# Summing the weighed rows of a cache line: four of the eight row sums move from TensorE to GpSimd

## The chip, the cores and the metric

The kernel runs on one core of one Trainium2 chip. The metric is device time in microseconds (us), the median of three runs. A core has the engines TensorE (PE: matmuls and transposes, with its weight loads listed as PEld), VectorE (DVE), ScalarE (ACT), GpSimd (POOL) and the queues that issue DMAs (here SP's and POOL's). They run side by side, each one in its own program order, and wait for each other on semaphores.

## The reference, cut to what matters

One layer of a hybrid decoder works on 1024 prompt tokens and on 8 sample sequences, each with one new token behind 4096 cached ones. The part that the change touches is the compressed branch of the samples: the cached rows of each block of 32 tokens are weighed with a learned vector for each position and summed, and the sums are projected.

```python
def compress_blocks(rows, cmp_pos, cmp_proj):
    B, N = rows.shape[:2]
    blk = rows.reshape(B, N // CMP_BLOCK, CMP_BLOCK, 2, N_KV, HEAD_DIM)
    summ = jnp.einsum('bnlcgd,cld->bncgd', blk, cmp_pos)
    return jnp.einsum('bncgd,cde->bncge', summ, cmp_proj)
...
past_c = pool_c[layer, page_table].reshape(DB, past_len, 2, N_KV, HEAD_DIM)
blocks = jnp.concatenate([compress_blocks(past_c, cmp_pos, cmp_proj),
                          compress_blocks(jnp.pad(kvc, padw), cmp_pos, cmp_proj)], axis=1)
```

Each of the 8 sequences has 128 such blocks. A token's row has 256 numbers: keys and values, two heads, 64 each.

## The kernel before

The whole layer is one hand-ordered program. Each engine has its own list of instructions; the order of the PSUM slots, and with it the order of TensorE's work, is written out in `psum_plan`. The change lies in the prompt's attention: 136 units (`attention_units`; for each tile of 128 queries one compressed unit and then, for each of 8 heads, a selected and a window unit). In unit a TensorE issues the scores of unit a (`SC`), the transposes of the probabilities of unit a-2 (`TR`) and the products with the values of unit a-3 (`PV`). VectorE adds the bias to the scores, ScalarE takes the exponentials and copies the transposed probabilities, VectorE weighs and adds the products. The queries of the next selected units are split into a high and a low part on the way (`queries_hi` on ScalarE, `queries_lo` on VectorE, tile `qS`).

Between these units the compressed branch of the samples is fed in. Its cached rows come in 32 lines: line n holds, for sequence n % 8, eight rows of each of the 128 blocks (the n // 8-th quarter of the 32 tokens). A line is a tile of 128 partitions by 8 rows by 256 numbers, 1 MB. Three buffers hold lines in turn (`gring[n % 3]`). The steps of a line are:

- GpSimd issues an indirect DMA that gathers it (`past_line`, L1352). The buffer of line n-3 has to be free: GpSimd waits until TensorE has summed that line. In `weigh_line` of GpSimd's program the gather of line n+1 is issued, and for lines 0, 8, 16 and 24 also two DMAs (L1366) that load the position weights of the next quarter into `posB`, once VectorE has weighed the line before.
- VectorE multiplies the whole line in place by `posB` (`weigh_line` of VectorE's program, L2189; the profile shows it as L1880, A<-A 128x2048). It stands at the end of unit 2 + 3n of VectorE's program and raises the semaphore `weighted`.
- TensorE sums the eight rows and transposes the sum in one go: for keys and for values eight transposes accumulate into the same PSUM columns (key `("sT", n)`, `add_tr` at L697). They stand at the end of unit 3 + 3n of TensorE's program, behind `PV`, and ahead of the scores of the next unit.
- VectorE adds the result to the sums of the sequence (`add_line`: L2200 copies for the first quarter, later ones add), one unit later.

Other lines that the prediction speaks of: L1343 is GpSimd's subtraction `kL = kTd - kH` over 4096 columns, ahead of this stage, which waits for ScalarE's copy `kH` (L1453); L1423 and L1272 are GpSimd's memsets of `qxz` and `pblk`; L2313 is VectorE's addition of the bias to the scores. L689, L693, L697, L1453 and L1880 are lines of helpers, so that each stands for many places.

Of the kernel before, what the change touches and what calls it, by code (L numbers as in the profile page):

```python
# [12 lines left out]
ALU = mybir.AluOpType  # L13
# [8 lines left out]
DB = 8  # L22
# [18 lines left out]
ROWS = 8  # L41
# [34 lines left out]
def token_tile(i):  # L76

    return (i * P, P) if i < NT else (T, DB)
# [117 lines left out]
def hymba_step(nc, x_prompt, x_sample, cache_kv_cmp, cache_kv_sel, cache_kv_win, state_ssm_re, state_ssm_im,  # L196
# [8 lines left out]
    with ctx:  # L205
# [3 lines left out]
        def sem(name):  # L209
            return ctx.enter_context(nc.semaphore(name))  # L210
# [37 lines left out]
        def at(first, *shape):  # L248
            n = int(np.prod(shape))
            v = A[:, first:first + n]  # L250
            if len(shape) == 2:
                v = v.rearrange("p (a b) -> p a b", b=shape[1])
            elif len(shape) == 3:
                v = v.rearrange("p (a b c) -> p a b c", b=shape[1], c=shape[2])
            elif len(shape) == 4:
                v = v.rearrange("p (a b c d) -> p a b c d", b=shape[1], c=shape[2], d=shape[3])
            return v
# [23 lines left out]
        gring = [at(30848, ROWS * 256), at(4128, ROWS * 256), at(6176, ROWS * 256)]  # L281
# [160 lines left out]
        mkv_out = sem("mkv_out")  # L442
        mkv_in = sem("mkv_in")
        weighted = sem("weighted")
        qxz_zero = sem("qxz_zero")
        b_in = sem("b_in")
        c_in = sem("c_in")
# [73 lines left out]
        def full(eng, key):  # L521

            eng.wait_ge(filled, U[key] + 1)

        def read_out(eng, key):

            eng.wait_ge(emptied[U[key] % 4], U[key] // 4 + 1)
# [59 lines left out]

        split = [(("wo", m), first_wo + m) for m in range(8)] + [(item, first_ffn + n) for n, item in enumerate(ffn)]
        split_number = {n: i for i, (_, n) in enumerate(split)}
        NWO = 8  # L590

# [14 lines left out]
        def _(sp):  # L606
# [17 lines left out]
            def past_parameters():  # L624
# [10 lines left out]
                for c in range(2):  # L635
                    for h in range(2):
                        sp.dma_start(pblk[64 * h:64 * h + 64, c, 64 * h:64 * h + 64], cmp_proj[0, c]).then_inc(pos_in, 16)

            for it, (src, kt, _) in enumerate(stream):
                if it == 2:  # L640
                    state_parameters()
# [37 lines left out]
        def _(pe):  # L679
            item = [0]  # L680

            def open_(key):

                if U[key] >= 4:
                    pe.wait_ge(emptied[U[key] % 4], U[key] // 4)
                return slot(key)

            def mm(out, lhsT, rhs, start=True, stop=True):
                return nc.tensor.matmul(out, lhsT=lhsT, rhs=rhs, start=start, stop=stop, skip_group_check=True)  # L689

            def tr(out, in_):
                b, n = in_.base_partition(), in_.shape[0]
                return nc.tensor.transpose(out, in_, ident[b:b + n, b:b + n])  # L693

            def add_tr(out, in_, start, stop):

                return nc.tensor.matmul(out, lhsT=in_, rhs=ident[:, :], is_transpose=True, start=start, stop=stop,  # L697
                                        skip_group_check=True)
# [124 lines left out]
            for i in range(NT + 1):  # L823
                c0, n = token_tile(i)
# [41 lines left out]
            for q in range(4):  # L866
                s = open_(("sst", q))
                for n in range(8):
                    r = q * 8 + n
# [4 lines left out]
            def compressed_branch(key):  # L874

                if key[0] == "sT":

                    n = key[1]
                    pe.wait_ge(weighted, n + 1)
                    s = open_(key)  # L880
                    for c in range(2):
                        for r in range(ROWS):
                            ins = add_tr(s[:, c * P:(c + 1) * P], gring[n % 3][:, r * 256 + c * P:r * 256 + (c + 1) * P],
                                         r == 0, r == ROWS - 1)
                    ins.then_inc(filled, 1)
                elif key[0] == "sP":

                    b = key[1]
                    pe.wait_ge(summ_ready, b + 1)
                    s = open_(key)  # L890
                    mm(s[:, 0:P], pblk[:, 0], summ[:, b, 0:P])
                    mm(s[:, P:2 * P], summ[:, b, P:2 * P], pblk[:, 1]).then_inc(filled, 1)
                elif key == "sc":

                    read_out(pe, ("sP", DB - 1))
                    read_out(pe, ("sP", DB - 2))
                    pe.wait_ge(qz_ready, 1)
                    s = open_(key)
                    for b in range(DB):
                        ins = mm(s[0:64, 0:P], qz[:, b], kcTs[:, b], b == 0, b == DB - 1)  # L900
                    ins.then_inc(filled, 1)
                elif key == "sps":

                    pe.wait_ge(pc_ready, 1)
                    s = open_(key)
                    mm(s[0:64, 0:P], same[:, :], Pc[0:64]).then_inc(filled, 1)
                elif key == "scT":
                    s = open_(key)
                    tr(s[:, 0:64], Pc[0:64]).then_inc(filled, 1)
                elif key == "sov":  # L910
                    read_out(pe, "scT")
                    s = open_(key)
                    for b in range(DB):
                        ins = mm(s[:, b * 8:b * 8 + 8], vcs[:, b], PcT[:, b * 8:b * 8 + 8])
                    ins.then_inc(filled, 1)
                elif key == "ix1":

                    pe.wait_ge(phys_ready, 1)
                    s = open_(key)
                    tr(s[0:SLOTS, 0:64], phys[0:64, 0:SLOTS]).then_inc(filled, 1)  # L920
                elif key == "ix2":
                    read_out(pe, "ix1")
                    s = open_(key)
                    mm(s[0:SL, 0:64], spread[:, :], p15[0:SLOTS]).then_inc(filled, 1)
# [4 lines left out]
            for a in range(n_at + AHEAD + 1):  # L929
                if a < n_at:  # L930
# [9 lines left out]
                    else:  # L940

                        n = (br - 1) * NKV + h // GQ
# [24 lines left out]
                if t >= 0:  # L967
                    i, h, br, k0, nk = AT[t]
                    g = h // GQ
                    read_out(pe, ("TR", t))  # L970
                    s = open_(("PV", t))
                    if br == 0:
                        for h in range(NH):
                            g = h // GQ
# [8 lines left out]
                for key in BETWEEN.get(a, []):  # L983
                    compressed_branch(key)
# [85 lines left out]
            for n in range(2 * DB):  # L1070
                b, g = n // 2, n % 2
# [9 lines left out]
            for key, brs in (("oT0", (0, 1)), ("oT1", (2,))):  # L1081
                s = open_(key)
                for br in brs:
                    for h in range(NH):
                        g = h // GQ
# [9 lines left out]
            for m in range(8):  # L1095
                item[0] += 1
                pe.wait_ge(w_lo, m + 1)
                a, b = ("wo", m, 0), ("wo", m, 1)
# [128 lines left out]
            for it, tile in enumerate(ffn):  # L1227
                pe.wait_ge(w_lo, NWO + it + 1)
                wh, wl = wH[it % 2], wL[it % 2]
                if tile[0] != "o":  # L1230
                    a, b = tile + (0,), tile + (1,)
# [11 lines left out]
                for m in (m0, m0 + 1):  # L1243
                    a, b = ("wf", grp, m, 0), ("wf", grp, m, 1)
# [9 lines left out]
                n = len(tiles) - 1  # L1254
# [6 lines left out]
        def _(pool):  # L1261
            own = Own(pool, pool_own)
            g = nc.gpsimd
# [52 lines left out]
            for i in range(NT + 1):  # L1316
                pool.wait_ge(kv_ready, i + 1)
                if i < NT:
                    rows = slice(i * P, (i + 1) * P)
# [14 lines left out]
            def bias_rows(h):  # L1334
                pool.dma_start(hank[:, h % 2], bass.AP(bias_dram.tensor, h * VL, [[1, P], [1, T]]))\
                    .then_inc(hank_in[h % 2], 16)
# [12 lines left out]
            def past_line(n):  # L1349
                if n >= 3:  # L1350
                    full(pool, ("sT", n - 3))
                pool.indirect_dma_start(out=gring[n % 3], out_offset=None, in_=pool_c,  # L1352
                                        in_offset=bass.IndirectOffsetOnAxis(ap=pline[:, n // DB, n % DB:n % DB + 1], axis=0))\
                    .then_inc(gat[n % 3], 16)

            def weigh_line(n):

                k, b = n // DB, n % DB
                if n + 1 < 4 * DB:
                    past_line(n + 1)  # L1360
                if b == 0:

                    if k:
                        pool.wait_ge(weighted, n)
                    for c in range(2):
                        pool.dma_start(posB[:, :, c * HD:(c + 1) * HD],  # L1366
                                       bass.AP(cmp_pos.tensor, (c * CB + k * ROWS) * HD,
                                               [[0, P], [HD, ROWS], [1, HD]])).then_inc(posB_in, 16)

            for h in range(2, NH):  # L1370
                full(pool, ("bt", h - 2))
                bias_rows(h)
# [16 lines left out]
                g.affine_select(out=far[:, h], in_=BT[:, h, T - P - WIN:T - WIN], compare_op=ALU.is_gt, fill=NEG,  # L1389
                                base=0, pattern=[[1, P]], channel_multiplier=-1).then_inc(far_ready, 1)  # L1390

            for n in range(2, 4 * DB):
                weigh_line(n)


            pool_s = cache_kv_sel[0].rearrange("n (a r) c g d -> (n a) (r c g d)", r=ROWS)
# [37 lines left out]
            for i in range(NT + 1):  # L1434
                n = token_tile(i)[1]
# [1230 lines left out]
```

## Time and profile before

| what | value |
|---|---|
| median of three runs | 2234.18 us |
| the three runs | 2224.9, 2234.18, 2234.93 us |
| span of the profiled execution, first to last instruction | 2221.5 us |
| PE busy, share of the span | 2010.8 us, 91% |
| DVE busy | 954.7 us, 43% |
| ACT busy | 621.7 us, 28% |
| POOL busy | 124.7 us, 6% |

The profile gives the profiled execution by its span alone; the shortest of the three runs is 3.4 us longer than that span and the median 12.7 us. Busy time is the union of the times in which an engine executed something. Matmuls are pipelined, so that a chain of 16 lasts far less than 16 times one of them.

### The profile page before, as it was taken

What the parts mean: (1) busy time and instruction counts of PE and PEld (TensorE: products, weight loads), DVE (VectorE), ACT (ScalarE), POOL (GpSimd) and SP (SyncE); (2) the same over time, 40 slices, a digit from 0 to 9 for tenths busy, and PEclk for the clock granted to TensorE, in tenths of its full rate; (3) what the DMA queues carried; (4) which work ended last, traced back from release to release, by engine and by line L of the source; (5) the groups of instructions that cost most, each with busy time, mean ns of one, the idle gap of its engine ahead of it and who ended that gap; (6) DMA issues with size and microseconds to landing.
All of it is one profiled execution on the core that took longest, in us unless ns stands there. A gap on an engine that the chain in (4) does not pass through costs nothing. (4 is left out here: it accounts for less than half of the span.)

```text
span 2221.5 us, 29586 instructions
## 1 busy us (share of the span) xinstructions
PE 2010.8 (91%) x11972; PEld 1742.2 (78%) x11972; DVE 954.7 (43%) x2319; ACT 621.7 (28%) x1225; POOL 124.7 (6%) x204
## 2 busy tenths in 40 slices
PE   6799899777899999968989998699999999999994
PEld 5586555566788888648966776699999999999993
DVE  6937945467776555124140133422223231313236
ACT  4022211433444645332242144311111111111112
POOL 2000101211110001200001000000000000000000
PEclk8899999779998998977979798799999999999997
DMA  6050030333331007742212001011111111111102
GB/s 162 20 163 11 25 109 19 126 125 132 125 123 58 1 1 171 168 99 73 81 57 85 30 15 43 26 47 47 45 49 46 41 55 38 58 39 55 31 20 86
DMA packets 127934, 150.20 MB, mean 68 GB/s; under 512 B 12840, under 2 KB 112344, under 8 KB 121624
## 3 DMA queue, kind: packets, MB, share of 16 engines
q1 hardware_dynamic: 111592, 70.21, 10.9%
q0 software_dynamic: 14336, 72.24, 10.7%
q10 hardware_dynamic: 1872, 5.86, 0.7%
q8 instruction: 96, 1.57, 0.3%
q14 instruction: 38, 0.31, 0.0%
HBM read 140.17 MB, written 12.31 MB: 69 GB/s over the span
## 5 line engine op out<-in xcount | busy, mean ns | idle before, releaser
L689 PE MATMUL PS<-A 128*128 128x64 f32 (+15 forms) x3728 | 711.5, 348 | 31.1 <-ACT A L1453 14.3
L689 PEld LDWEIGHTS PS<-A 128*128 128x128 f32 (+4 forms) x3728 | 519.6, 193 | 212.6 <-issue 85.5
L693 PE MATMUL PS<-ident,A 128*128 128x128 f32 (+9 forms) x1512 | 242.9, 307 | 97.4 <-ACT A L1453 32.4
L1453 ACT ACTIVATE A<-PS 128x344 f32<-128x344 f32 (+17 forms) x378 | 208.7, 570 | 405.8 <-PE PS L689 342.5
L693 PEld LDWEIGHTS PS<-ident,A 128*128 128x128 f32 (+9 forms) x1512 | 192.6, 154 | 134.2 <-issue 25.1
L1880 DVE TENSOR_TENSOR A<-A 128x16 f32<-128x16 f32 (+12 forms) x273 | 215.2, 796 | 120.3 <-ACTq L1773 109.0
L689 PE MATMUL PS<-hH,wL 128*128 128x344 f32 x1056 | 224.6, 321 | 6.1 <-issue 6.1
L689 PE MATMUL PS<-hL,wH 128*128 128x344 f32 x1056 | 224.4, 321 | 0.0
L689 PE MATMUL PS<-hH,wH 128*128 128x344 f32 x1056 | 223.7, 320 | 0.0
L689 PEld LDWEIGHTS PS<-hH,wL 128*128 128x128 f32 x1056 | 177.4, 189 | 7.3 <-issue 7.3
L1453 ACT ACTIVATE A<-A,st 128x640 f32<-128x640 f32 (+9 forms) x149 | 116.7, 784 | 228.2 <-DVE st L2313 217.2
L689 PEld LDWEIGHTS PS<-hL,wH 128*128 128x128 f32 x1056 | 178.0, 189 | 0.0
L689 PEld LDWEIGHTS PS<-hH,wH 128*128 128x128 f32 x1056 | 177.3, 188 | 0.0
L1880 DVE TENSOR_TENSOR wL<-wRaw,wH 128x1024 fp32r<-128x1024 f32 (+2 forms) x76 | 82.1, 1082 | 208.7 <-ACT wH L1453 208.5
L1880 DVE TENSOR_TENSOR A<-A,PS 128x688 f32<-128x688 f32 (+2 forms) x136 | 82.4, 640 | 116.6 <-PE PS L689 113.3
L1453 ACT ACTIVATE wH<-wRaw 128x1024 fp32r<-128x1024 f32 (+2 forms) x76 | 71.7, 944 | 213.0 <-PE PS L689 213.0
L689 PE MATMUL PS<-gH,wL 128*128 128x344 f32 x528 | 114.2, 325 | 8.5 <-DVE A L1880 4.2
L689 PE MATMUL PS<-gL,wH 128*128 128x344 f32 x528 | 112.5, 321 | 0.0
L689 PE MATMUL PS<-gH,wH 128*128 128x344 f32 x528 | 111.8, 320 | 0.0
L1880 DVE TENSOR_TENSOR gRaw<-gRaw,PS 128x688 f32<-128x688 f32 (+1 forms) x44 | 28.5, 689 | 183.1 <-PE PS L689 183.1
L697 PE MATMUL PS<-ident,A 128*128 128x128 f32 x512 | 78.6, 318 | 24.1 <-DVE A L1880 24.0
L689 PEld LDWEIGHTS PS<-gH,wL 128*128 128x128 f32 x528 | 87.5, 188 | 15.0 <-issue 15.0
(277 smaller groups left out, 1887.3 us busy)
## 6 DMA issues: line engine op xcount, KB each, us to landing
wRaw<-in_ffn_wi SPq DMA_DIRECT2D x44, 512.0 KB, 3.8
wRaw<-in_ffn_wo SPq DMA_DIRECT2D x28, 384.0 KB, 3.1
A<-in_cache_mem_kv POOLq DMA_DIRECT2D x16, 512.0 KB, 7.4
A<-in_x_prompt SPq DMA_DIRECT2D x8, 512.0 KB, 7.3
A<-in_w_in SPq DMA_DIRECT2D x8, 512.0 KB, 10.6
A<-in_xkv SPq DMA_DIRECT2D x8, 512.0 KB, 4.0
A<-bias_by_distance POOLq DMA_DIRECT2D x8, 512.0 KB, 3.8
A<-out SPq DMA_DIRECT2D x16, 256.0 KB
```

The lines of the kernel that those rows point to most:

```text
L689: return nc.tensor.matmul(out, lhsT=lhsT, rhs=rhs, start=start, stop=stop, skip_group_check=True)
L693: return nc.tensor.transpose(out, in_, ident[b:b + n, b:b + n])
L697: return nc.tensor.matmul(out, lhsT=in_, rhs=ident[:, :], is_transpose=True, start=start, stop=stop, skip_group_check=True)
L1453: return a_.activation(out, in_, func, **kw)
L1880: return v.tensor_tensor(out, a, b, op)
```

## The change

GpSimd gets a step for each line, `halve_line`: it waits until VectorE has weighed the line, and adds rows 4 to 7 of it onto rows 0 to 3 in place, 1024 columns of 128 partitions, and raises a new semaphore `halved`. TensorE waits for `halved` where it waited for `weighted`, and sums four rows with four transposes for keys and four for values, 8 in place of 16 for each line. The steps of lines 0 and 1 stand behind the stores of the states and the masks (`affine_select`) in GpSimd's program; the others each stand behind `weigh_line(n)` of GpSimd's program, which issues the gather of line n+1, and ahead of `weigh_line(n + 1)`.

```diff
@@
+        halved = sem("halved")
@@ TensorE, compressed_branch
-                    pe.wait_ge(weighted, n + 1)
+                    pe.wait_ge(halved, n + 1)
                     s = open_(key)
                     for c in range(2):
-                        for r in range(ROWS):
+                        for r in range(ROWS // 2):
                             ins = add_tr(s[:, c * P:(c + 1) * P], gring[n % 3][:, r * 256 + c * P:r * 256 + (c + 1) * P],
-                                         r == 0, r == ROWS - 1)
+                                         r == 0, r == ROWS // 2 - 1)
                     ins.then_inc(filled, 1)
@@ GpSimd
+            def halve_line(n):
+
+                pool.wait_ge(weighted, n + 1)
+                rows = gring[n % 3].rearrange("p (a x) -> p a x", a=2)
+                g.tensor_tensor(rows[:, 0], rows[:, 0], rows[:, 1], ALU.add).then_inc(halved, 1)
+
@@ GpSimd, behind the affine_selects
-            for n in range(2, 4 * DB):
-                weigh_line(n)
+            for n in range(4 * DB):
+                if n >= 2:
+                    weigh_line(n)
+                halve_line(n)
```

## Rows read from the trace of the kernel before

**Rows 1.** Busy time, stretch of the 32 lines (columns: engine busy, clock, DMA share, GB/s)

```profile
431.00:723.00 292.00, 252.41 (x1796) 228.74 (x1796) 198.66 (x716) 117.20 (x315) 33.35 (x35) 0.89 0.34 111
```

**Rows 2.** Instructions of L697 (durations ns min/median/max, first and last start)

```profile
L697 PE MATMUL PS<-ident,A x512: 272/273/476, 431.1 to 723.4; 128*128 128x128 f32 x171
```

**Rows 3.** Waits in the stretch 425 to 730 (us in total, times, longest)

```profile
PE PS L697 <- DVE A L1880: 24.0, 23, 3.6
POOL A L1352 <- PE PS L697: 169.7, 21, 10.4
```

**Rows 4.** Timeline of PE: chains of lines 0, 1, 8, 12, 16, 29 and scores after

```profile
431.08 3.29 PE L697 MATMUL PS<-ident,A 128*128 128x128 f32 x16
...
439.06 3.67 PE L697 MATMUL PS<-ident,A 128*128 128x128 f32 x16 [1.09 <-DVE A L1880]
442.38 0.46 PE L689 MATMUL PS<-kL,qS 128*128 128x128 f32 x1
...
503.87 3.67 PE L697 MATMUL PS<-ident,A 128*128 128x128 f32 x16 [3.65 <-DVE A L1880]
...
537.87 1.97 PE L697 MATMUL PS<-ident,A 128*128 128x128 f32 x16 [0.69 <-DVE A L1880]
539.60 0.42 PE L689 MATMUL PS<-kL,qS 128*128 128x384 f32 x1
...
571.05 3.27 PE L697 MATMUL PS<-ident,A 128*128 128x128 f32 x16 [2.65 <-DVE A L1880]
...
700.15 3.54 PE L697 MATMUL PS<-ident,A 128*128 128x128 f32 x16
```

**Rows 5.** Timeline of DVE: weighing of lines 0, 8, 12, 29, and work behind it

```profile
426.11 2.28 DVE L1880 TENSOR_TENSOR A<-A 128x2048 f32<-128x2048 f32 x1
...
501.52 2.29 DVE L1880 TENSOR_TENSOR A<-A 128x2048 f32<-128x2048 f32 x1 [2.66 <-DMA A<-in_cmp_pos]
...
535.53 2.28 DVE L1880 TENSOR_TENSOR A<-A 128x2048 f32<-128x2048 f32 x1
537.85 0.29 DVE L1880 TENSOR_TENSOR qS<-A,qS 64x128 fp32r<-64x128 f32 x1
...
540.23 0.56 DVE L2313 CUSTOM_DVE_ANT_0 A<-PS,A 128x384 f32<-128x384 f32 x1 [1.04 <-PE PS L689]
...
695.97 2.28 DVE L1880 TENSOR_TENSOR A<-A 128x2048 f32<-128x2048 f32 x1
```

**Rows 6.** Timeline of ACT and POOL ahead of the stage: copy and subtraction

```profile
359.06 3.62 ACT L1453 ACTIVATE kH<-kTd 128x4096 fp32r<-128x4096 f32 x1
...
362.76 8.91 POOL L1343 TENSOR_TENSOR kL<-kTd,kH 128x4096 fp32r<-128x4096 f32 x1 [60.60 <-ACT kH L1453]
```

**Rows 7.** Groups of POOL instructions: two memsets (busy us, mean ns)

```profile
L1423 POOL MEMSET A<- 128x1024 f32 x1 | 1.0, 951 | 143.7 <-PE PS L689 143.7
...
L1272 POOL MEMSET pblk<- 128x256 f32 x1 | 0.3, 301 | 0.0
```

**Rows 8.** Timeline of POOL around the weighing of line 7

```profile
489.17 0.94 POOL L1352 DMA_INDIRECT A<-in_cache_kv_cmp,pline  x1 [10.52 <-PE PS L689]
494.17 1.91 POOL L1366 DMA_DIRECT2D A<-in_cmp_pos  x2 [4.07 <-DVE A L1880]
496.38 1.01 POOL L1352 DMA_INDIRECT A<-in_cache_kv_cmp,pline  x1 [0.30 <-PE PS L693]
```

**Rows 9.** DMA issues, 493 to 503, then 406 to 412 (median us to landing)

```profile
A<-in_cmp_pos POOLq DMA_DIRECT2D x2, 256.0 KB, 5.3
...
A<-in_cmp_pos POOLq DMA_DIRECT2D x2, 256.0 KB, 8.1
```

**Rows 10.** Busy time, chain to chain, lines 8, 12, 16 (columns as Rows 1)

```profile
503.87:512.76 8.89, 7.39 (x40) 6.97 (x40) 5.35 (x22) 3.12 (x11) 0.99 (x1) 0.72 0.34 118
537.87:545.81 7.94, 6.82 (x50) 5.74 (x50) 6.11 (x24) 3.56 (x10) 0.94 (x1) 1.00 0.38 134
571.05:581.17 10.12, 9.76 (x66) 8.76 (x66) 7.32 (x28) 4.10 (x10) 0.99 (x1) 0.87 0.30 105
```

## The prediction

> **What bounds the kernel now.** I first read the busy times of the stretch in which the 32 lines are summed [rows 1]: of 292 us TensorE is busy for 252, VectorE for 199, GpSimd for 33. By shares alone TensorE is the engine to relieve and GpSimd has room. Next, the instructions that the change halves [rows 2]: 512 transposes, 16 for each line. Then the waits [rows 3]: TensorE waited 23 times, 24.0 us in all, ahead of these very transposes, and the releaser is VectorE's weighing of the line. That is the reading that decides: the summing stands behind the weighing, and the new addition goes between the two.
>
> The timeline shows how tight this is. Line 12 is weighed from 535.53 for 2.28 us, so until 537.81 [rows 5], and its first transpose starts at 537.87 [rows 4], 0.06 us later. I went through all 32 chains in this way: in 27 or 28 of them the chain starts within 0.1 us of the end of the weighing, in those without a recorded wait too, because there TensorE's previous products end at about the same moment. Only the chains of lines 0 and 29 (and, by less, of 17 and 30) start clearly later. So TensorE has no slack ahead of the chain that an extra step could use.
>
> Behind the chain there is none either. The next scores follow the chain in TensorE's program (539.60 for line 12 [rows 4]), and VectorE, done with its work for the unit before, waits 1.04 us for them until 540.23 [rows 5]. From there bias, exponential, transposes and products of two units lead to the next weighing. Weighing, chain, scores and the next weighing are one loop, and what is put into it lengthens it.
>
> **The addition.** The trace has one GpSimd operation of this kind: the subtraction of two SBUF tiles, 4096 columns in 8.91 us [rows 6]. A fixed part of 0.08 us comes from the two memsets, 951 ns for 1024 columns and 301 ns for 256 [rows 7]: (951 - 301) / 768 = 0.85 ns for a column, which leaves 84 ns. So 1024 columns take 0.08 + (8.91 - 0.08) / 4 = 2.29 us. Bounds: not under the 0.95 us of a memset of that size, which reads nothing; above, 0.29 us more if VectorE's subtraction for `qS`, which starts 0.04 us behind the weighing [rows 5], holds it up, so 2.58 us. I take 2.29, as the subtraction is by far the nearest row. GpSimd started 0.08 us after the copy that it waited for (359.06 + 3.62 = 362.68, start 362.76 [rows 6]). The chain then starts 0.08 + 2.29 + 0.06 = 2.43 us behind the weighing where it was 0.06: 2.37 us later.
>
> Here a page bears on it. The Trainium skill, SBUF — State Buffer, section Who interferes with whom, says that a VectorE instruction with two SBUF inputs and a GpSimd instruction that reads SBUF exclude each other for the whole of whichever starts first. No row of this trace has such a pair at once: during the long subtraction VectorE read one input from PSUM. By that rule the `qS` subtraction would hold the addition up in some half of the lines, about 4 us in all, and the sum below would be 73 instead of 69.
>
> **The transposes that go.** At the full clock, 16 transposes occupy TensorE's order for 539.60 - 537.87 = 1.73 us, at half the clock for 442.38 - 439.06 = 3.32 us [rows 4]; eight fewer save 0.87 and 1.66 us. The new semaphore and VectorE's instructions cost nothing more: VectorE still raises the same semaphore at the same point.
>
> **Line by line.** A chain at the full clock (19 lines: 9 to 14, 17 to 22, 24 to 28, 30, 31) moves by 2.37 - 0.87 = +1.50 us, 28.5 in all. Chains at half the clock (lines 1 to 6 and 8, seven like the row at 439.06) move by 2.37 - 1.66 = +0.71, 5.0 in all. Line 16 was in between (its chain 3.27 us): about +0.9. Line 0 was weighed by 428.39 [rows 5] and summed only at 431.08 [rows 4], so the addition is hidden and half of the chain, 1.5 us, is won. Line 29 was weighed by 698.25 and summed at 700.15: 0.5 us late, 1.6 us saved, -1.1. Together 28.5 + 5.0 + 0.9 - 1.5 - 1.1 = 31.8 us.
>
> **What is queued behind the waiting GpSimd.** Its queue now waits for each weighing. The gather of line n+1 is issued behind the addition to line n-1 instead of behind the summing of line n-2. So it goes out later, but it still has a whole line's time, about 8 us, before it is due. That holds except at the turn of a quarter. There (lines 8, 16 and 24) the position weights are loaded as soon as line 7, 15 or 23 is weighed, and the weighing of line 8 already waits 2.66 us for them [rows 5]; so this load is on the path, and the three lines are priced by it instead of by their chain. Now the load stands behind the addition (2.37 us) and behind the gather of line 9, which went out at 489.17 before and now directly precedes it (0.94 us [rows 8]): 3.3 us later. It also lands behind that gather. The load took 5.3 us to land with the gather ahead of it long issued, and 8.1 us at the start of the stage, issued right behind gathers [rows 9]. That bounds the turn between +3.3 and +6.1 us; the new order has one gather right ahead where that start had two, so I take the middle, 4.7, three times: 14.1 us. The sum is 31.8 + 14.1 = 46 us.
>
> **The clock.** The longer wait leaves TensorE idle for 2.4 us and more ahead of each chain. Two rows show what followed such a wait: after 3.65 us the chain of line 8 ran at 1.2 GHz (3.67 us) and after 2.65 us most of line 16's (3.27 us) [rows 4]. Over the lines from these chains on, the mean grant was 0.72 for 8.89 us and 0.87 for 10.12 us, against 1.00 in line 12 [rows 10]. At half speed that is (1 - 0.72) x 2 x 8.89 = 5.0 us slow, of which half, 2.5 us, is lost, and 2.6 us slow, 1.3 lost; the mean is 1.9 us. Of the 22 chains that have the full clock now (the 19 and lines 7, 15, 23), 12 already have one of the 23 waits [rows 3] with 0.4 us or more, so that with 2.37 added they come nearest to these two rows. I price those 12: 12 x 1.9 = 23 us. Both ends are kept: none and all 22 (42 us).
>
> The Trainium skill, TensorE: Matmul & The Clock Gate, Part 1, gives the throttled state as the default, released by activity. The two rows agree with it, and by that rule more idling gives more time at 1.2 GHz; it is the third rival's direction.
>
> **Sum.** +46 + 23 = +69 us. Against the profiled execution's span of 2221.5 that is 2290; the median of the runs lies 12.7 us above that span, and on it the forecast is 2234.2 + 69 = 2303 us. Nothing later wins it back: all stages that follow stand behind these units in TensorE's order.
>
> **Rivals.**
> 1. TensorE sets the pace and the addition hides on an idle GpSimd. Then half of all chain time is won: 22 x 1.73 + 7 x 3.32 + about 9 for lines 0, 16, 29 = 70 us, half 35, so 2199 us. For it: TensorE's 252 of 292 us. Against it: 27 or 28 chains that start as their weighing ends. It decides from the point at which the addition takes less than 0.87 - 0.08 = 0.79 us; even the memset is above that. Chance 0.04.
> 2. The addition is far quicker than the subtraction, near the memset's 0.95 us. Then +0.16 x 19 - 0.63 x 7 - 3 + 3 x 2.0 = about +2 us, 2236 us. Against it: the subtraction, 2.3 times as long for a column. Chance 0.05.
> 3. The clock falls ahead of all 22 chains and the weights land as late as behind gathers (+6.1): 46 + 42 + 4 = +92, 2326 us. For it: both rows with a wait over 2.6 us. Against it: half the lines would wait only 2.4 to 2.6. Chance 0.15.
> 4. The clock holds, as idle moments are spread anyway: +46, 2280 us. For it: line 12 kept the full clock with its wait of 0.69 us [rows 4]. Chance 0.20.
>
> The forecast itself has 0.56. The range takes rivals 3 and 4 in with their bounds: from 2280 less 10 (the lower bound at the turns, a slightly quicker addition) to 2326 plus 4: 2270 to 2330 us. A change of 0.5% (11 us) is about what a measurement can tell here, as the three runs themselves differ by 0.45%. Faster by more has rival 1's 0.04, within it rival 2's 0.05, slower 0.91.
>
> **What would show it.** In the profile of the changed kernel: 32 GpSimd additions of about 2.3 us, each started within 0.1 us of the end of a weighing; TensorE's wait ahead of L697 at about 32 x 2.5 = 80 us instead of 24, with GpSimd as releaser; chains of 0.9 or 1.7 us; the load of the position weights issued some 3.3 us later behind its weighing, VectorE's wait for it up from 2.66 us; a granted clock under 0.89 in the stretch, which is some 360 us instead of 292. The prediction is wrong if additions take under 1 us, if chains no longer start as the step before them ends, or if VectorE's weighing moves ahead of TensorE by enough to hide the addition.

## The result, and the profile after

The changed kernel takes 2307.14 us (median of four runs, 2298.17 to 2310.93). The kernel before took 2230.66 us beside it (four runs, 2224.9 to 2234.93). The ratio is 1.0348, with a 95% interval of 1.0323 to 1.0373: 76 us slower. The forecast was 2303 us in a range of 2270 to 2330.

The loss lies in the stretch of the 32 lines. From the start of the first weighing to the end of the last it took 721.63 - 426.11 = 295.5 us before and 798.97 - 427.54 = 371.4 us after, 75.9 us more. The two profiled spans (2221.5 and 2307.2) differ by 10 us more than that. These 10 us lie outside the stretch, in work that the change doesn't touch, and are of the size by which runs of one kernel differ.

Busy times of the stretch from the first chain to the end of the last (columns as in [rows 1], which they answer):

```profile
432.42:802.85 370.43, 266.17 (x1545) 243.98 (x1545) 243.02 (x718) 118.87 (x318) 108.22 (x66) 0.72 0.26 87
```

The stretch went from 292 to 370 us. TensorE has 256 transposes fewer and is nevertheless busy for longer, because its granted clock fell from 0.89 to 0.72. GpSimd is busy for 108 us in place of 33, VectorE for 243 in place of 199 for the same 718 instructions or so. The last difference I had not expected: 36 of these 44 us are one kind of instruction, VectorE's product with the gates, which has its own run below (e7).

GpSimd's additions (group with busy us and mean ns, idle before and releaser), and the waits of the stretch 425 to 805 that answer to [rows 3]:

```profile
L1375 POOL TENSOR_TENSOR A<-A 128x1024 f32<-128x1024 f32 x32 | 76.5, 2391 | 268.0 <-DVE A L1889 268.0
```

```profile
PE PS L698 <- POOL A L1375: 99.0, 31, 6.3
...
DVE A L1889 <- DMA A<-in_cmp_pos: 6.0, 3, 2.6
```

An addition lasts 2.39 us (2.29 in the prediction). TensorE waits for it 31 times, 99 us in all, where it waited 24 us for the weighing. (The new lines shift the numbers of helpers: L1880 is now L1889, L697 is L698, L689 is L690, L693 is L694.)

Line 19 in the timeline of the changed kernel:

```profile
637.69 2.28 DVE L1889 TENSOR_TENSOR A<-A 128x2048 f32<-128x2048 f32 x1
...
640.01 0.28 DVE L1889 TENSOR_TENSOR qS<-A,qS 64x128 fp32r<-64x128 f32 x1
640.06 2.44 POOL L1375 TENSOR_TENSOR A<-A 128x1024 f32<-128x1024 f32 x1 [7.82 <-DVE A L1889]
...
641.26 1.26 DVE L1889 TENSOR_TENSOR st<-st,gates 128x1 f32<-128x1 f32 x1
...
642.55 1.97 PE L698 MATMUL PS<-ident,A 128*128 128x128 f32 x8 [3.15 <-POOL A L1375]
...
644.17 0.78 PE L690 MATMUL PS<-kL,qS 128*128 128x512 f32 x1
...
645.41 0.69 DVE L2322 CUSTOM_DVE_ANT_0 A<-PS,A 128x512 f32<-128x512 f32 x1 [2.83 <-PE PS L690]
```

The weighing ends at 639.97, the addition starts 0.09 us later and ends at 642.50, the chain starts 0.05 us behind it. TensorE has been idle for 3.15 us, and its chain of 8 takes 644.17 - 642.55 = 1.62 us: the 1.2 GHz level, against 1.73 us for 16 transposes at 2.4 GHz in [rows 4]. So in this line the halved chain saves 0.1 us. VectorE then waits 2.83 us for the next scores (1.04 us in line 12 of [rows 5]). Of the 32 chains, 20 took 1.5 us or more.

The turn of a quarter, with GpSimd's queue and VectorE's next weighing (answering to [rows 8] and the weighing of line 8 in [rows 5]):

```profile
501.38 2.44 POOL L1375 TENSOR_TENSOR A<-A 128x1024 f32<-128x1024 f32 x1 [6.61 <-DVE A L1889]
503.97 0.95 POOL L1353 DMA_INDIRECT A<-in_cache_kv_cmp,pline  x1 [0.15 <-issue]
504.92 1.91 POOL L1367 DMA_DIRECT2D A<-in_cmp_pos  x2
```

```profile
511.89 2.29 DVE L1889 TENSOR_TENSOR A<-A 128x2048 f32<-128x2048 f32 x1 [2.57 <-DMA A<-in_cmp_pos]
```

Addition, gather, load: the order foreseen. The load is issued 3.6 us behind the end of the weighing (501.29), where it was 0.3. One sign that I had named did not show: VectorE waits 2.57 us for the load and not more than the 2.66 of before, because its own work ahead of line 8 ended 3.0 us later too.

### The profile page after: what moved, and what is told of

It is laid out like the page before. It is cut to its first block and busy times, and to the rows that moved or that the text cites. A ratio compares the mean times of both kernels' runs of the same rounds, so it can differ in the third digit from the quotient of the medians.

```text
span 2307.2 us, 29106 instructions
## 1 busy us (share of the span) xinstructions
PE 2025.4 (88%) x11716; PEld 1759.5 (76%) x11716; DVE 998.9 (43%) x2319; ACT 621.8 (27%) x1225; POOL 202.1 (9%) x236
## 3 DMA queue, kind: packets, MB, share of 16 engines
q1 hardware_dynamic: 111592, 70.21, 10.5%
## 5 line engine op out<-in xcount | busy, mean ns | idle before, releaser
L690 PE MATMUL PS<-A 128*128 128x64 f32 (+15 forms) x3728 | 732.2, 356 | 26.6 <-issue 13.9
L690 PEld LDWEIGHTS PS<-A 128*128 128x128 f32 (+4 forms) x3728 | 545.3, 202 | 205.3 <-issue 85.9
L694 PE MATMUL PS<-ident,A 128*128 128x128 f32 (+9 forms) x1512 | 255.4, 318 | 101.0 <-ACT A L1462 31.3
L694 PEld LDWEIGHTS PS<-ident,A 128*128 128x128 f32 (+9 forms) x1512 | 200.7, 159 | 137.4 <-ACT A L1462 25.1
L1889 DVE TENSOR_TENSOR A<-A 128x16 f32<-128x16 f32 (+12 forms) x273 | 215.1, 796 | 121.9 <-ACTq L1782 109.3
L690 PE MATMUL PS<-hH,wL 128*128 128x344 f32 x1056 | 224.6, 321 | 6.1 <-issue 6.1
L690 PE MATMUL PS<-hL,wH 128*128 128x344 f32 x1056 | 224.7, 321 | 0.0
L690 PE MATMUL PS<-hH,wH 128*128 128x344 f32 x1056 | 223.8, 320 | 0.0
L690 PEld LDWEIGHTS PS<-hH,wL 128*128 128x128 f32 x1056 | 177.5, 189 | 7.3 <-issue 7.3
L690 PEld LDWEIGHTS PS<-hL,wH 128*128 128x128 f32 x1056 | 178.2, 189 | 0.0
L690 PEld LDWEIGHTS PS<-hH,wH 128*128 128x128 f32 x1056 | 177.4, 189 | 0.0
L1889 DVE TENSOR_TENSOR wL<-wRaw,wH 128x1024 fp32r<-128x1024 f32 (+2 forms) x76 | 82.1, 1081 | 209.0 <-ACT wH L1462 208.7
L698 PE MATMUL PS<-ident,A 128*128 128x128 f32 x256 | 54.7, 384 | 99.0 <-POOL A L1375 99.0
L1889 DVE TENSOR_TENSOR A<-A,PS 128x688 f32<-128x688 f32 (+2 forms) x136 | 82.4, 640 | 117.8 <-PE PS L690 114.4
L698 PEld LDWEIGHTS PS<-ident,A 128*128 128x128 f32 x256 | 43.1, 197 | 103.7 <-POOL A L1375 103.6
L690 PE MATMUL PS<-gH,wL 128*128 128x344 f32 x528 | 114.8, 326 | 8.4 <-DVE A L1889 4.2
L690 PE MATMUL PS<-gL,wH 128*128 128x344 f32 x528 | 113.0, 323 | 0.0
L690 PE MATMUL PS<-gH,wH 128*128 128x344 f32 x528 | 112.3, 321 | 0.0
L1889 DVE TENSOR_TENSOR gRaw<-gRaw,PS 128x688 f32<-128x688 f32 (+1 forms) x44 | 28.4, 688 | 183.2 <-PE PS L690 183.2
```

What stands on the lines that cost most here:

```text
L1889: return v.tensor_tensor(out, a, b, op)
```

## The experiments

All times are medians. The experiments stand beside their own runs of the kernel before (2226.6 us for e1 to e4, 2223.8 for e5 to e8, 2223.6 for e9 to e12). The ratio to these is given with its 95% interval. "Line n grows" means that the time from the weighing of line n to the next weighing is longer than in the kernel before.

**e1: the saving alone**

```diff
 (kernel before)
-                        for r in range(ROWS):
+                        for r in range(ROWS // 2):
...
-                                         r == 0, r == ROWS - 1)
+                                         r == 0, r == ROWS // 2 - 1)
```

> The saving alone: TensorE sums only rows 0 to 3 of a line and leaves rows 4 to 7 out; GpSimd adds nothing, and TensorE waits for the weighing as before. Loop theory: each chain stands on the loop weighing, chain, scores, weighing, so half of the chain time is won: chains of 0.87 us in place of 1.73 and of 1.66 in place of 3.32, together about 35 us, so about 2196 us (2190 to 2205). Rival (TensorE has slack at the chain, and the transposes are not on the path): within 5 us of before, about 2230.

Measured: 2210.1 us, ratio 0.9933 (0.991 to 0.9956): 15 us won by the ratio, 16 by the medians, less than half of 35. The weighings of lines 19 and 20 and what stands between them on TensorE and ScalarE (first group the kernel before, second e1):

```profile
595.81 2.29 DVE L1880 TENSOR_TENSOR A<-A 128x2048 f32<-128x2048 f32 x1
...
599.88 0.48 PE L689 MATMUL PS<-kL,qS 128*128 128x512 f32 x1
...
600.68 0.63 PE L693 MATMUL PS<-ident,A 128*128 128x128 f32 x4
...
604.34 2.29 DVE L1880 TENSOR_TENSOR A<-A 128x2048 f32<-128x2048 f32 x1
```

```profile
588.62 2.29 DVE L1880 TENSOR_TENSOR A<-A 128x2048 f32<-128x2048 f32 x1
...
592.05 0.72 ACT L1453 ACTIVATE A<-A,st 128x512 f32<-128x512 f32 x1 [2.89 <-DVE st L2313]
...
592.07 0.50 PE L689 MATMUL PS<-kL,qS 128*128 128x512 f32 x1
...
593.49 0.63 PE L693 MATMUL PS<-ident,A 128*128 128x128 f32 x4 [0.69 <-ACT A L1453]
...
597.06 2.28 DVE L1880 TENSOR_TENSOR A<-A 128x2048 f32<-128x2048 f32 x1
```

The weighings start 8.44 us apart, in the kernel before 8.53. In lines 17 to 26 the shorter chain wins almost nothing. Lines 0 to 8 win 10.5 us together, lines 1 to 3 of them 1.3 to 1.7 us each (6.9 in place of 8.2 to 8.6). (Lines 27 to 29 win 4.4 more. Line 29, whose chain was slow in the profiled kernel before, is shorter in e9 and e10 too, where the chain is not halved.)

Line 19 shows why. Its next scores start 1.16 us behind the end of the weighing (592.07), 0.62 us sooner than before. But TensorE's transposes of the probabilities (L693) start 2.58 us behind it in both kernels: in e1 they wait 0.69 us for ScalarE, which has itself waited 2.89 us for VectorE's scores (L2313, the addition of the bias). So here the chain alone is not what holds the loop up: behind a weighing VectorE and ScalarE have as much to catch up on as the whole chain takes. The loop theory holds for the early lines, and the rival for lines 17 to 26. The clock is not the reason in lines 17 to 23, where the mean grant is 1.00 in both kernels. In lines 8 to 16, where less is won than foreseen too, it fell from 0.95 to 0.80, and what of the missing gain is the clock's was not separated.

**e2: the cost alone**

```diff
 (changed kernel)
-                g.tensor_tensor(rows[:, 0], rows[:, 0], rows[:, 1], ALU.add).then_inc(halved, 1)
+                g.tensor_tensor(at(2048, ROWS * P), rows[:, 0], rows[:, 1], ALU.add).then_inc(halved, 1)
...
-                        for r in range(ROWS // 2):
+                        for r in range(ROWS):
```

> The cost alone: GpSimd makes the same addition behind each weighing, but writes it to a tile that nobody reads, and TensorE waits for it and then sums all eight rows with 16 transposes. Loop theory: the changed kernel plus the eight transposes that come back, 0.8 us each line at the full clock and 1.6 at half, and most chains of the changed kernel ran at half: 30 to 50 us on top of 2307, so 2337 to 2357. Rival (the change loses by something other than this wait, such as GpSimd's addition disturbing VectorE, while the saved transposes count for nothing): the same as the changed kernel, about 2307.

Measured: 2333.05 us, ratio 1.0486 (1.0458 to 1.0514), 106 us over its kernel before. That is 26 us over the changed kernel by the medians and 30 by the differences to their own kernels before: just below the forecast 30 to 50, and far from the rival's nothing. With the addition in front, the transposes are on the path again, and leaving eight of them out is worth twice what it is worth in e1.

**e3: TensorE kept busy during its wait**

```diff
 (changed kernel)
-                    pe.wait_ge(halved, n + 1)
                     s = open_(key)
+                    for _ in range(12):
+                        tr(s[:, 512:512 + P], ident[:, :])
+                    pe.wait_ge(halved, n + 1)
```

> The changed kernel, and TensorE issues 12 transposes of the identity into an unused part of the same PSUM slot ahead of its wait for the addition (1.3 us at the full clock, 2.5 at half, less than the wait of about 3 us). If the clock that falls in this wait costs what I put it at (about 30 of the 76 us), the chains run 0.9 us in place of 1.6 and the time is 2270 to 2290. Rival (the fallen clock costs nothing by itself, the loop is bound by VectorE, ScalarE and GpSimd): 2300 to 2312, the same as the changed kernel or a little more.

Measured: 2272.78 us, ratio 1.0207 (1.0181 to 1.0232): 34 us less than the changed kernel (30 by the differences to their own kernels before), with 384 transposes more. Busy times of its stretch (columns as above):

```profile
435.20:773.90 338.70, 268.31 (x1919) 242.92 (x1918) 240.08 (x715) 118.81 (x318) 108.41 (x66) 0.89 0.29 96
```

The granted clock is back at the 0.89 of the kernel before, and most chains take 0.85 us. The loss that is left, 46 us against its own kernel before, is the loss at the mean clock of the kernel before. Line by line the clock is not the same: the chains of lines 1, 2 and 4 to 6 were slow before and are fast here, those of lines 21 and 24 are slower. The weighings of lines 19 and 20 are 10.16 us apart here (623.24 and 633.40 below), 1.63 us more than the 8.53 of before; lines 18 and 20 are longer by 1.35 and 1.49. I had worked out 1.50.

```profile
623.24 2.29 DVE L1891 TENSOR_TENSOR A<-A 128x2048 f32<-128x2048 f32 x1
...
633.40 2.28 DVE L1891 TENSOR_TENSOR A<-A 128x2048 f32<-128x2048 f32 x1
```

**e4, e5, e6: the summing one unit later**

```diff
-BETWEEN = {a + 1: [("sT", n)] for a, n in LINE_AT.items()}
+BETWEEN = {a + 2: [("sT", n)] for a, n in LINE_AT.items()}
...
-                if a - 2 in LINE_AT:
-                    add_line(LINE_AT[a - 2])
+                if a - 3 in LINE_AT:
+                    add_line(LINE_AT[a - 3])
```

e4 is this on the changed kernel.

> The changed kernel with the summing of each line (and the reading of the sum) one unit later, so that the addition has a whole unit in which to end. Loop theory: the wait of 96 us ahead of the chains is gone, and the chains are halved: under 2200 us, faster than before, with a wait of under 10 us ahead of the chains. Rival (the addition costs through contention with VectorE or through the later loads and gathers, not through its place in the loop): still 2270 or more.

Measured: 2265.16 us, ratio 1.0173 (1.0147 to 1.0198). The wait is gone as foreseen, and the time is not: TensorE now waits elsewhere (waits of e4, stretch 425 to 790):

```profile
PE PS L694 <- DVE st L2322: 46.2, 29, 5.4
...
PE PS L698 <- POOL A L1375: 2.2, 4, 0.7
```

The granted clock of e4's stretch is 0.74, nearly as low as in the changed kernel:

```profile
434.30:773.60 339.30, 266.31 (x1561) 237.49 (x1562) 241.04 (x723) 120.50 (x322) 108.51 (x66) 0.74 0.29 95
```

L694 are the transposes of the probabilities, and they wait for VectorE's scores. One candidate for the new wait stood in e4's timeline:

```profile
621.91 2.45 POOL L1375 TENSOR_TENSOR A<-A 128x1024 f32<-128x1024 f32 x1 [5.58 <-DVE A L1889]
...
623.11 1.27 DVE L1889 TENSOR_TENSOR st<-st,gates 128x1 f32<-128x1 f32 x1
```

VectorE's product of one number for each partition, 0.15 us before, lasts until the addition ends. e5 and e6 were made to tell this from the place itself. e5 is the new place on the kernel before, with no addition:

> The kernel before with only the place moved: the summing of all eight rows (and the reading of the sum) one unit later, no addition on GpSimd. Run e4 took 2265 us with this place, eight transposes and the addition. Lock theory (in e4 VectorE's product with the gates, 128x1 with two inputs in SBUF, lasted 1.3 to 1.6 us in place of 0.15 until the addition ended, and this is what TensorE then waited for): the place costs nothing and saves the 24 us wait in part, 2205 to 2235 us. Rival (the later place itself costs, since TensorE waits for VectorE's probabilities in any order): 2240 us or more.

Measured: 2276.03 us, ratio 1.025 (1.0218 to 1.0282). The rival holds: the place alone costs 52 us. The same wait is there without any addition (first line e5, second the kernel before):

```profile
PE PS L693 <- DVE st L2313: 37.8, 29, 2.2
...
PE PS L693 <- DVE st L2313: 0.9, 3, 0.4
```

Behind each weighing VectorE is late with the scores that it could not treat meanwhile, and in the old order TensorE fills that time with the chain. One unit later, the chain no longer stands in the gap. The granted clock fell as well: it is 0.80 in e5's stretch, where it was 0.89:

```profile
433.30:779.80 346.50, 286.43 (x1817) 262.51 (x1818) 200.53 (x724) 119.54 (x322) 33.27 (x35) 0.80 0.28 93
```

Seven lines whose chains keep the full clock (12, 22, 24 to 27, 30) grow by 0.9 us in the mean; fourteen whose chains were fast before and run near the 1.2 GHz pace here (7, 9 to 11, 13 to 15, 17 to 21, 23, 28) grow by 2.8. How much of the loss is the order by itself, and how much the clock that fell with it, was not separated. e4 lies 14 us below e5 by the differences to their own kernels before (38.6 and 52.3): with this place the halving itself wins, but less than the place loses.

e6 is e4, and VectorE's product takes the gate as a scalar:

```diff
-                        tt(st[:, 56 + rn:57 + rn], st[:, 48 + rn:49 + rn], gates[:, i, 3 * h + br:3 * h + br + 1])\
+                        v.tensor_scalar(st[:, 56 + rn:57 + rn], st[:, 48 + rn:49 + rn],
+                                        gates[:, i, 3 * h + br:3 * h + br + 1], None, ALU.mult)\
```

> Run e4 (addition on GpSimd, summing one unit later), and VectorE's product with the gates takes the gate as a scalar operand, so that it has one tensor input. Lock theory: this product is back at about 0.15 us while GpSimd adds, and of the 30 to 45 us that it lost most comes back: 2220 to 2245 us. Rival (what lengthened the product is not the second input): it still lasts over 1 us beside the addition, 2258 to 2270 us.

Measured: 2268.46 us, ratio 1.0219 (1.0186 to 1.0252), no better than e4. The product itself is cured (e6, beside an addition):

```profile
617.41 2.45 POOL L1375 TENSOR_TENSOR A<-A 128x1024 f32<-128x1024 f32 x1 [5.58 <-DVE A L1889]
...
618.61 0.20 DVE L2361 TENSOR_SCALAR st<-st,gates 128x1 f32<-128x1 f32 x1
```

So the lock theory was right about the instruction and wrong about the time.

**e7: the same edit of the product on the changed kernel**

> The changed kernel, and VectorE's product with the gates takes the gate as a scalar operand. In the changed kernel this product lasted 0.56 us in the mean in place of 0.15, some 33 us in all. Loop theory: VectorE waits for TensorE behind it anyway (2.8 us in the line from 637.7), so this is hidden: 2300 to 2312 us. Rival (the lock is a good part of the loss of 76 us): 2285 us or less.

Measured: 2308.72 us, ratio 1.0401 (1.0359 to 1.0442): as the changed kernel (85 us over its own kernel before, where the changed kernel lost 76). The growth of this product, 36 us over the whole stretch (89 times from 0.15 to 0.56 us), is hidden: VectorE waits for TensorE behind it.

**e8: the weights of a quarter loaded early**

```diff
-                if b == 0:
-
-                    if k:
-                        pool.wait_ge(weighted, n)
+                if n == 0 or b == 4 and k < 3:
+
+                    k = (n + 4) // DB
+                    if k == 1:
+                        pool.wait_ge(states_out, 64)
+                    elif k:
+                        pool.wait_ge(weighted, (k - 1) * DB)
...
-                        pool.dma_start(posB[:, :, c * HD:(c + 1) * HD],
+                        pool.dma_start([posB, posB2][k % 2][:, :, c * HD:(c + 1) * HD],
...
+        posB2 = at(2048, ROWS, P)
...
-                tt(r, r, posB.rearrange("p r (c d) -> p (r c) d", c=2).unsqueeze(2)
+                tt(r, r, [posB, posB2][k % 2].rearrange("p r (c d) -> p (r c) d", c=2).unsqueeze(2)
```

> The changed kernel with a second buffer for the position weights, each quarter's weights loaded four lines ahead, so that the turn of a quarter waits for no load. I had priced the three turns at 4.7 us each. The lines that end in a turn last 12.9, 13.0 and 13.4 us in the changed kernel, their neighbours 10.4 to 13.1: the load costs 2 to 3 us at the first two turns and little at the third, so 5 us in all come back, with some of the clock 5 to 10: 2297 to 2302 us. Rival (the load is hidden at the turns): within 3 us of the changed kernel.

Measured: 2298.37 us, ratio 1.0347 (1.0316 to 1.0379). Against e7 on the same chip, which has the time of the changed kernel, 10 us less; by the difference to its own kernel before, 2 us less than the changed kernel. The lines that end in a turn show the edit itself: from one weighing to the next 9.90, 10.39 and 12.36 us where the changed kernel had 12.88, 12.95 and 13.38, so 3.0 + 2.6 + 1.0 = 6.6 us. But the whole stretch is only 2.7 us shorter than in the changed kernel (368.7 and 371.4), since other lines gave the rest back; why was not tried. So the load is on the path at the turns, and that 5 to 10 us of the kernel's time come back is not shown.

**e9 and e10: what helps the kernel before**

e9 is e8's edit on the kernel before.

> The kernel before with the second buffer for the position weights of run e8. Before waits 2.66 and 2.01 us for these loads at two turns and just meets the third: 4 to 7 us less than before. Rival (VectorE's wait there is slack for TensorE): within 2 us of before.

Measured: 2216.79 us, ratio 0.996 (0.9944 to 0.9975), 6.8 us won.

```diff
 (e9)
-                    pe.wait_ge(weighted, n + 1)
                     s = open_(key)
+                    for _ in range(6 if n <= 10 else 0):
+                        tr(s[:, 512:512 + P], ident[:, :])
+                    pe.wait_ge(weighted, n + 1)
```

> As e9, and in lines 0 to 10 TensorE issues 6 transposes of the identity into an unused part of the PSUM slot ahead of its wait for the weighing (0.65 us at the full clock, 1.25 at half; it waits 1.1 to 1.4 us there). If, as in e3, this keeps the clock up, 8 chains of 3.3 us become 1.7 and the scores between them go faster: 12 to 20 us less than e9. Rival (these lines have too little other work and the clock is at 1.2 GHz all the same): within 4 us of e9.

Measured: 2208.0 us, ratio 0.9923 (0.9908 to 0.9938), the best of all versions: 9 us under e9, less than the forecast 12 to 20. Five of the chains 1 to 8 now take 1.72 us, one 2.49 and two about 3; but the chains of lines 13 and 15, untouched by the edit, fell to 3.1 and 3.3 us in the profiled execution, which gives a part back. That execution was the slowest of the six (2215.6 us), so whether this is what the median falls short by is not shown.

**e11: the addition made twice**

```diff
 (changed kernel)
+                g.tensor_tensor(at(2048, ROWS * P), rows[:, 0], rows[:, 1], ALU.add)
                 g.tensor_tensor(rows[:, 0], rows[:, 0], rows[:, 1], ALU.add).then_inc(halved, 1)
```

> The changed kernel, and ahead of each addition GpSimd makes the same addition into a tile that nobody reads, 32 more of 2.3 us. Loop theory (what stands between weighing and chain lengthens the loop by its whole length): 31 x 2.3 = 71 us and perhaps some clock, 2375 to 2390 us. Rival (a part of it disappears in slack elsewhere in the loop): 2350 us or less.

Measured: 2385.08 us, ratio 1.0722 (1.0701 to 1.0744), 78 us over the changed kernel: the 32 additions of 2.3 us and a little clock, for all 32 chains run at the 1.2 GHz pace here. The loop takes the whole length of what is put into it.

**e12: the addition on VectorE**

```diff
 (kernel before, and the sum over four rows of e1)
-                tt(r, r, posB.rearrange("p r (c d) -> p (r c) d", c=2).unsqueeze(2)
-                   .to_broadcast([P, 2 * ROWS, NKV, HD])).then_inc(weighted, 1)
+                own.then(tt(r, r, posB.rearrange("p r (c d) -> p (r c) d", c=2).unsqueeze(2)
+                            .to_broadcast([P, 2 * ROWS, NKV, HD])))
+                rows = gring[n % 3].rearrange("p (a x) -> p a x", a=2)
+                tt(rows[:, 0], rows[:, 0], rows[:, 1], ALU.add).then_inc(weighted, 1)
```

> The change with the addition made by VectorE itself, right behind the weighing, and nothing on GpSimd. By the weighing (2.285 us for 2048 columns) it lasts 1.14 us and 0.1 us for the wait on the weighing: half of GpSimd's. Loop theory (the length of the step between weighing and chain is what counts): +1.2 - 0.87 = +0.35 us a line at the full clock and -0.45 at half, but +1.2 where shorter chains win nothing, as in the later lines of e1: 2230 to 2255 us. Rival (the loss comes from GpSimd as an engine, and without it the saved transposes win as in e1): 2215 us or less.

Measured: 2265.28 us, ratio 1.0172 (1.0146 to 1.0198): slower than before by 42 us, 10 us over the upper end of my forecast. Weighing and addition together take 3.54 us in place of 2.28, so 1.26 us more on the path. Its stretch, from the first chain to the last:

```profile
431.70:767.80 336.10, 261.83 (x1544) 235.36 (x1543) 238.45 (x746) 117.50 (x316) 33.45 (x35) 0.74 0.28 96
```

The granted clock is 0.74. I had left the clock out of this forecast; that it makes up the missing part was not tried.

The four kernels that sum with eight transposes and keep the place thus form a row. With about 0 (e1), 1.3 (e12), 2.5 (the change) and 4.7 us (e11) put between weighing and chain, they take 16 us less than their own kernels before, and 42, 76 and 161 us more, the clock's part included (0.84, 0.74, 0.72 and 0.68 in their stretches).

## Why the prediction was right

1. **The chain starts when the weighing ends, and the addition goes in between: right.** All 32 additions start about 0.1 us behind a weighing, and in lines 1 to 31 the chain starts 0.05 to 0.1 us behind the addition. e11 shows that such a step counts in full.
2. **The addition, 2.29 us: 2.39 measured.** Sixteen additions last 2.34 us, and 2.44 the sixteen ahead of which VectorE's `qS` subtraction had started 0.05 us before. That is the pair that the Trainium skill, SBUF — State Buffer, section Who interferes with whom, speaks of. Its direction agrees, but the subtraction cost the addition 0.10 us and not the 0.24 us that it still ran.
3. **+1.50 us a line at the full clock: right in most lines, too low in the sum.** In e3, with the mean clock of the kernel before, twelve of these lines grow by 0.96 to 1.70 us (1.44 in the mean). The six others (9, 10, 11, 14, 21 and 24) grow by 2.05 to 3.05, so that the 18 lines that a weighing follows make 33 us and not 27. Why these six grow by more was not tried.
4. **The turns, 14.1 us: too high.** These lines grew by 2.94, 3.18 and 3.65 us, 9.8 in all (9.5 in e3). The load is issued 3.2 to 3.3 us later as worked out. From its issue to the weighing behind it passed 6.97, 7.09 and 7.57 us, where it was 7.35, 7.18 and 7.15. So the 1.4 us a turn that I had added for landing behind a gather did not come.
5. **The clock, 23 us: about right.** Holding it wins 34 us by the medians and 371.4 - 342.4 = 29 us in the stretch. Of these 29, 24 lie in the lines that the term was worked out for, and 5 in lines whose chains were slow in the kernel before as well. I had priced 12 of the 22 chains; 11 ran at the 1.2 GHz pace, and three (13, 18 and 20) in between. In e3 a few of them are still slow (21 and 24, for instance), so 24 us is what holding the clock in most of them won.
6. **No slack behind the chain: not so in the later lines.** e1 wins 15 us and not 35, so the price of rival 1, 2199 us, was wrong too: a saving that costs nothing would have given 2215 or so. In the sum this did no harm, since with the addition in front the chain is on the path again (e2).
7. **VectorE's instructions cost nothing more: right for the time only.** They grew by 44 us in the stretch; e7 takes the larger part of that away and the time does not fall.

In all the forecast was +69 us and the change measured +76. That the loss of e3 is 46 us, just the sum without the clock, is in part luck: the full-clock lines took more than their term and the turns less.

Rival 1 is out by the 31 waits for the addition, rivals 2 and 4 by its 2.39 us and the clock of 0.72. Of rival 3, half came true for the clock (11 of 22 chains) and nothing to speak of for the weights: the weighing behind them came at most 0.42 us later after their issue, not 2.8.

## What to carry to other kernels

An engine that is 91% busy is not relieved by taking work from it at a point where it waits for someone else; look for the releaser of the wait ahead of that work before counting what it saves, and price the step that goes in between by its whole length. A chain of instructions that seems to be pure cost can be filling a gap that another engine leaves: shortening it (e1) or moving it (e5) then wins little or loses. A wait on TensorE cost its own length here and, through the granted clock, more in what followed; transposes that nobody reads, issued in the wait, won some 30 us (e3), and 9 us in the kernel before (e10).

## What the runs showed of the hardware that was not expected

- While GpSimd added two SBUF tiles, a VectorE product of 128x1 with two SBUF inputs lasted 1.26 us in place of 0.15 and ended with the addition (642.52 and 642.50); with one tensor input and a scalar it lasted 0.20 us beside an addition (e6), as it did everywhere else in that run. The Trainium skill, SBUF — State Buffer, section Who interferes with whom, states this exclusion, and here it holds for the tiniest instruction.
- One tensor input alone was no protection. In line 11 of the changed kernel VectorE's maximum over 128x8, with one tensor and a constant, lasted 2.25 us in place of 0.17 and ended 0.02 us behind the addition; in lines 16 and 28 it went the same way.

```profile
547.74 2.34 POOL L1375 TENSOR_TENSOR A<-A 128x1024 f32<-128x1024 f32 x1 [9.26 <-DVE A L1889]
...
547.85 2.25 DVE L2287 TENSOR_SCALAR cst<-cst 128x8 f32<-128x8 f32 x1
```

- The idle time ahead of a chain alone did not tell its clock. In the changed kernel the chain of line 11 ran at the 1.2 GHz pace (1.62 us) after 1.86 us of idling, and that of line 23 at the full one (0.85 us) after 3.01 us. What settles it between these was not tried.
